# Masks of the triangular inverses and the scan's state additions from VectorE to GpSimd; the first transposed inverse as a copy of a product

### What does this kernel compute?

```python
def rwkv7_step(state, inp):
    r_t, w_t, k_t, v_t, kk_t, a_t = inp
    sa = jnp.einsum('bhvk,bhk->bhv', state, -kk_t)
    state = (state * w_t[:, :, None, :] + sa[..., None] * (kk_t * a_t)[:, :, None, :]
             + v_t[..., None] * k_t[:, :, None, :])
    y = jnp.einsum('bhvk,bhk->bhv', state, r_t)
    return state, y
```

### What was edited?

1. The 24 masks are multiplied on GpSimd instead of DVE. GpSimd takes mask 0 and mask 1 at step 0, and mask n + 1 at step n. From mask 6 on it waits for G n-2, which read the same buffer of `mb`; masks 2 to 5 wait for the eye-add that read it.
2. At level 0, G n takes `w` (the eye-add's result) instead of `mb`, so its product is already the transposed `mb + eye`. ACT copies it straight into `z`, and the four DVE additions into `z` fall away. G 0 to G 3 now wait for the eye-add (`s_wv`), no longer for the mask (`s_mb`).
3. The scan's addition into `s1` is done on GpSimd in the chunks 0 to 6, and is left out in chunk 7, where nothing reads it.
4. Waits are adapted: D 4 waits for ACT's copies as before, and for nothing of DVE; the next state's scaling waits for the GpSimd addition that reads the old one.

```diff
@@ gpsimd
         for what, n, i in self.order:
+            if what == "level":
+                if n == 0:
+                    pool.wait_ge(self.i_sm, 16)
+                    pool.wait_ge(self.i_la, 16)
+                    pool.wait_ge(self.s_pc, 16)
+                    self.masked(pool, 0)
+                if n + 1 < 4 * self.levels:
+                    self.masked(pool, n + 1)
+            if what == "as" and n < NCH - 1:
+                pool.wait_ge(self.s_st, n + 1)
+                if n:
+                    pool.wait_ge(self.s_tmp, n)
+                self.nc.gpsimd.tensor_tensor(m.s1[:, :, :], m.s[:, n % 2, :, :], m.kv[:, :, n, :], ALU.add
+                                             ).then_inc(self.s_s1, 1)
@@ level_g
-        pe.wait_ge(self.s_mb, n + 1)
+        if lv:
+            pe.wait_ge(self.s_mb, n + 1)
+        else:
+            pe.wait_ge(self.s_wv, n + 1)
...
-        if lv:
-            pe.wait_ge(self.s_z, n - 3)
+        if lv >= 2:
+            pe.wait_ge(self.s_z, n - 7)
...
+                left = m.mb[rows, n % 2, c, :] if lv else m.w[rows, i, c, :]
@@ level_d
-            pe.wait_ge(self.s_z, n)
+            if n == 4:
+                pe.wait_ge(self.s_pc, 16)
+            else:
+                pe.wait_ge(self.s_z, n - 4)
@@ scalar
-                nc.scalar.activation(m.g[:, n % 2, :, :], b[n % 2][:, :].rearrange("p (c t) -> p c t", t=CH), ACT.Copy
+                out = m.g[:, n % 2, :, :] if n >= 4 else m.z[:, n, :, :]
+                nc.scalar.activation(out, b[n % 2][:, :].rearrange("p (c t) -> p c t", t=CH), ACT.Copy
@@ vector
                 if n == 0:
                     dve.wait_ge(self.s_pc, 16)
-                    self.masked(dve, 0)
                 if n >= 6:
                     self.update(dve, n - 2)
-                if n + 1 < 4 * self.levels:
-                    self.masked(dve, n + 1)
...
             if what == "as":
-                dve.wait_ge(self.s_st, n + 1)
-                nc.vector.tensor_tensor(m.s1[:, :, :], m.s[:, n % 2, :, :], m.kv[:, :, n, :], ALU.add).then_inc(self.s_s1, 1)
...
                 if n:
                     dve.wait_ge(self.s_y, n)
+                    dve.wait_ge(self.s_s1, n)
@@ masked
-        if n >= 2:
-            dve.wait_ge(self.s_lg, n - 1)
+        if n >= 6:
+            pool.wait_ge(self.s_lg, n - 1)
         if 2 <= n < 6:
-            dve.wait_ge(self.s_wv, n - 1)
-        self.nc.vector.tensor_tensor(m.mb[:, n % 2, :, :], m.abk[:, 0, i, :, :], self.mask(lv), ALU.mult).then_inc(self.s_mb, 1)
+            pool.wait_ge(self.s_wv, n - 1)
+        self.nc.gpsimd.tensor_tensor(m.mb[:, n % 2, :, :], m.abk[:, 0, i, :, :], self.mask(lv), ALU.mult).then_inc(self.s_mb, 1)
@@ update
-            dve.wait_ge(self.s_gc, n + 1)
-            nc.vector.tensor_tensor(m.z[:, i, :, :], m.g[:, n % 2, :, :], eye, ALU.add).then_inc(self.s_z, 1)
```

More of the change, by code:

```diff
@@ L1337, in level_g @@
             pe.wait_ge(self.s_gc, n - 1)
-        if lv:
-            pe.wait_ge(self.s_z, n - 3)
+        if lv >= 2:
+            pe.wait_ge(self.s_z, n - 7)
         for c in range(NCH):
             for rows in HALVES:
+                left = m.mb[rows, n % 2, c, :] if lv else m.w[rows, i, c, :]
                 rhs = m.z[rows, i, c, :] if lv else self.k["ident"][rows, rows]
-                mm = self.nc.tensor.matmul(self.b[n % 2][rows, CH * c:CH * c + CH], lhsT=m.mb[rows, n % 2, c, :], rhs=rhs,
-                                           start=True, stop=True)
+                mm = self.nc.tensor.matmul(self.b[n % 2][rows, CH * c:CH * c + CH], lhsT=left, rhs=rhs, start=True, stop=True)
         mm.then_inc(self.s_lg, 1)
@@ L1626, in mask, with masked @@
         return v.unsqueeze(1).broadcast_to([P, NCH, CH])
-    def masked(self, dve, n):
+    def masked(self, pool, n):
         m, lv, i = self.m, n // 4, n % 4
-        if n >= 2:
-            dve.wait_ge(self.s_lg, n - 1)
+        if n >= 6:
+            pool.wait_ge(self.s_lg, n - 1)
         if 2 <= n < 6:
-            dve.wait_ge(self.s_wv, n - 1)
-        self.nc.vector.tensor_tensor(m.mb[:, n % 2, :, :], m.abk[:, 0, i, :, :], self.mask(lv), ALU.mult).then_inc(self.s_mb, 1)
+            pool.wait_ge(self.s_wv, n - 1)
+        self.nc.gpsimd.tensor_tensor(m.mb[:, n % 2, :, :], m.abk[:, 0, i, :, :], self.mask(lv), ALU.mult).then_inc(self.s_mb, 1)
     def update(self, dve, n):
```

### Where does the old version spend its time?

The page is one execution under the profiler, slowest core; times in us unless marked ns, Lnnn a source line. Parts: engine busy times, 40 slices in busy tenths (PEclk is TensorE's granted clock), DMA queues, the critical chain, the costliest instruction groups (busy, mean ns, idle before and its releaser), DMA issues.

```text
span 1859.5 us, 28324 instructions
## 1 busy us (share of the span) xinstructions
PE 1774.6 (95%) x11768; PEld 1426.3 (77%) x11768; DVE 956.5 (51%) x1642; ACT 535.3 (29%) x1082; POOL 701.0 (38%) x333
## 2 busy tenths in 40 slices
PE   8999998999889989889999999999998999999999
PEld 5678777877766767767888888877786688888887
DVE  6676247666646355665656561133334366565411
ACT  3111113444323445543322220034223332222100
POOL 4343101000244132135655554452224475555542
PEclk9999999999899999999999999998999899999999
DMA  5222130000132321122332323221112123232332
GB/s 172 79 80 88 32 103 3 3 2 2 59 115 73 112 85 63 40 91 70 102 102 91 103 92 101 93 94 46 62 53 68 57 93 102 93 100 94 99 100 70
DMA packets 43505, 143.54 MB, mean 77 GB/s; under 512 B 5305, under 2 KB 7115, under 8 KB 43250
## 3 DMA queue, kind: packets, MB, share of 16 engines
q1 hardware_dynamic: 43378, 141.73, 23.3%
HBM read 139.07 MB, written 4.08 MB: 77 GB/s over the span
## 4 chain that ended last, share of the span: by engine, by line
PE 63%; DVE 5%; ACT 3%; issue 1%; POOL 1%; DVEq 0%; ACTq 0%; POOLq 0%
PE all_p_bank L206 19%; PE all_p_bank L207 18%; PE all_p_bank L208 18%; DVE l_sc L2478 1%; PE all_p_bank L2177 1%; PE all_p_bank L2390 1%; PE all_p_bank L2153 1%; DVE l_mx L2484 1%; PE all_p_bank L2419 0%; PE all_p_bank L2857 0%; PE all_p_bank L1904 0%; PE all_p_bank L2852 0%; DVE b_whi L180 0%; PE all_p_bank L2839 0%; POOL b_wlo L187 0%
## 5 line engine op out<-in xcount | busy, mean ns | idle before, releaser
L187 POOL TENSOR_TENSOR b_wlo<-b_raw,b_whi 128x1024 fp32r<-128x1024 f32 x238 | 580.6, 2443 | 782.7 <-DVE b_whi L180 778.8
L206 PE MATMUL all_p_bank<-b_hi,b_whi 128*128 128x512 f32 x1248 | 507.6, 407 | 11.4 <-issue 6.1
L207 PE MATMUL all_p_bank<-b_lo,b_whi 128*128 128x512 f32 x1248 | 489.6, 392 | 0.0
L208 PE MATMUL all_p_bank<-b_hi,b_wlo 128*128 128x512 f32 x1248 | 489.5, 392 | 0.0
L180 DVE CAST b_whi<-b_raw 128x1024 fp32r<-128x1024 f32 x238 | 186.2, 789 | 447.8 <-PE all_p_bank L208 430.3
L206 PEld LDWEIGHTS all_p_bank<-b_hi,b_whi 128*128 128x128 f32 x1248 | 236.5, 189 | 80.1 <-issue 25.4
L208 PEld LDWEIGHTS all_p_bank<-b_hi,b_wlo 128*128 128x128 f32 x1248 | 236.2, 189 | 51.0
L207 PEld LDWEIGHTS all_p_bank<-b_lo,b_whi 128*128 128x128 f32 x1248 | 236.5, 189 | 50.3 <-issue 5.1
L206 PE MATMUL all_p_bank<-f_mhi,b_whi 128*128 128x512 f32 x352 | 136.9, 389 | 0.0
L207 PE MATMUL all_p_bank<-f_mlo,b_whi 128*128 128x512 f32 x352 | 136.9, 389 | 0.0
L208 PE MATMUL all_p_bank<-f_mhi,b_wlo 128*128 128x512 f32 x352 | 136.9, 389 | 0.0
(11 more groups left out here) (452 smaller groups left out, 2667.1 us busy)
## 6 DMA issues: line engine op xcount, KB each, us to landing
b_raw<-in_w_up SPq DMA_DIRECT2D x88, 512.0 KB, 3.6
b_raw<-in_w_down SPq DMA_DIRECT2D x44, 512.0 KB, 3.7
b_raw<-in_w_in SPq DMA_DIRECT2D x32, 512.0 KB, 3.7
b_raw<-in_w_out SPq DMA_DIRECT2D x24, 512.0 KB, 3.7
b_raw<-in_w_gla SPq DMA_DIRECT2D x22, 512.0 KB, 3.6
b_raw<-in_w_diff SPq DMA_DIRECT2D x20, 512.0 KB, 3.7
b_raw<-in_w_mem SPq DMA_DIRECT2D x8, 512.0 KB, 3.8
all_x<-in_x SPq DMA_DIRECT2D x8, 256.0 KB, 5.4
```

What stands on the lines that cost most here:

```text
L187: self.nc.gpsimd.tensor_tensor(self.lo[:, n % SLOTS, :], self.raw[:, n % RAWS, :], self.hi[:, n % SLOTS, :].bitcast(F32), ALU.subtract).th ...
L206: nc.tensor.matmul(acc, lhsT=left[0], rhs=right[0], start=first, stop=False)
L207: nc.tensor.matmul(acc, lhsT=left[0], rhs=right[1], start=False, stop=False)
L208: return nc.tensor.matmul(acc, lhsT=left[1], rhs=right[0], start=False, stop=last)
```

### How fast was the old version?

| | us |
|---|---|
| runs shown: lowest, median, highest of 3 | 1857.23, 1861.16, 1862.93 |
| the profiled execution's own time | 1861.29 |
| its span in the trace | 1859.5 |
| PE busy in the span | 1774.6 (95%) |
| DVE busy | 956.5 (51%) |
| GpSimd busy | 701.0 (38%) |
| level steps 0 to 5 (G 0 to G 5), from the trace | 282.96 to 299.44 |
| level steps 6 to 23 | about 301 to 395 |
| scan | about 427 to 490 |

### What was expected?

The prediction took PE as the bound in steps 6 to 23 and the scan, but a chain of small steps at level 0. It summed 1861.29 + 5.1 - 1.1 = 1865.3 us, range 1859 to 1871.

### What happened to the run time?

The kernel needs nearly the same time, 0.44% more.

Six executions each: the change took 1868.17 us in the median (1866.06 to 1871.73), the kernel before 1860.2 (1857.23 to 1862.93). The ratio is 1.0044, with a 95% interval of 1.0030 to 1.0058: **slower by 0.44%, 8 us**. The profiled execution took 1871.73, 10.4 us more than that of before.

A forecast was written before the change was run, and what follows sets the result against it.

The forecast's parts named there:

- 0.60: Whole kernel: chance given to the prediction's own case, 1861.5 to 1867 us, all within 0.3% and so no change.
- the sum: Whole kernel: 1861.29 + 5.1 lost at level 0 - 1.1 gained = 1865.3 us, 0.2% slower.
- the clock rival: Level 0: granted clock stays at 0.50 for over two thirds of 284 to 304 us; 1870 us; chance 0.22.
- Level 0: First level: nothing covers GpSimd's masks, so E 4 starts at 306.2 instead of 301.08, 5.1 us late.
- the walk: Level 0: the chain of ropes, masks, eye-adds and G products followed at assumed prices, from 282.31 us to E 4 at 306.2.
- The gain of 0.7 us in steps 6 to 23: Steps 6 to 23: PE's two waits for z vanish because DVE writes z earlier without a mask ahead; at most 0.7 us.
- The 0.4 us of the scan's last chunk: Scan, chunk 7: s1 ahead of rhs is gone, so PE's 0.44 us idle ahead of the last u goes; 0.4 us gained.
- From E 4 on PE carries on as before: Behind level 0: PE is the bound again, so the 5.1 us lateness reaches the program's end whole.
- Masks at twice their price: Level 0: masks 0, 1, 3, 4 and 5 cost 2.5 us each on GpSimd, 6.0 us more; 1871 us; chance 0.06.
- every G waiting: All 24 masks: two buffers give no cover, each mask costs its full difference, 14 us; 1875 us; chance 0.05.
- DVE as a hidden bound: Steps 6 to 23: PE's busy rows hide waits, so 18 masks give 12 us back; 1854 us; chance 0.07.

The follow-up runs named there:

- the two delays: Kernel before, plus eight, then seven, extra multiplications on DVE ahead of mask 0, nothing moved to GpSimd: 1864.9 us (1.0048) and 1867.9 us (1.0031).
- delay again: Kernel before, plus seven extra multiplications on DVE one behind the other ahead of mask 0, written where mask 1 overwrites: 1867.9 us, ratio 1.0031.
- the kernels with 5.35 us of idle time: Kernel before with copied z, all masks on DVE, first level's masks and eye-adds paired at its start, no s1 in chunk 7; run twice: 1857.0, 1858.6 us.
- the first delay: Kernel before, plus eight extra multiplications on DVE ahead of mask 0, with results put into `z` and `av`: 1864.9 us, ratio 1.0048.
- copy only: Kernel before with the copied z alone (G of level 0 reads w, four z additions gone), all masks on DVE: 1860.2 us, ratio 1.0010.

### Why the prediction came out as it did

The time, 1868.2, lies inside the range and 2.9 us above the point; but 0.60 stood on no difference that can be told, and the kernel is slower by 0.44%: 8.0 us, where the sum had 4.0. That the range held is owed to its upper end, which the clock rival set.

*Level 0: right.* G 0 at 286.75 (forecast 286.75), G 3 at 297.88 (297.9), eye-add 3 held up to 1.74 us, mask rows of 1.26. G 5 came at 304.93 instead of 303.5: the clock was at 0.50 from 297.63 to 301.04, so that G 3 took 1.98 us and the swap behind it 1.73, where the walk had 1.15 and 1.12; D 4, which it had at the lower clock, came at the full one. So E 4 is 5.76 us late, where the term was 5.1. What the walk did not tell apart is that half of the new idle time is the copy's, which makes G wait for the eye-add; the run with the copy alone shows it.

*The gain of 0.7 us in steps 6 to 23: wrong.* PE's waits for z are there as before:

```profile
PE all_p_bank L1374 <- DVE l1z_z L1662: 0.7, 2, 0.5
```

Without a mask on DVE the two waits are the same, so it was not masks that held z up. The 0.4 us of the scan's last chunk were right: the last u follows the one before it after 6.2 us instead of 6.7.

*"From E 4 on PE carries on as before": the step that failed.* PE's products did keep their distances up to the scan. From there on PE's lateness is not a constant. Behind E 4 the change's PE is busy 4.4 us longer than before and idle 0.2 us longer; 2.8 us of that come in the one stretch of 1.2 GHz at the start of the scan. In the two delays it is busy 1.8 and 0.6 us less and idle 2.6 and 3.1 us less. The sum has no term for this: 8.0 measured, less 5.8 of the level, plus 0.4 of the last chunk, leaves 2.6 us. An estimate from the runs is near it: a mean clock of 0.9758 against 0.9777 is 0.0019 x 1860 = 3.5 us, which with 5.5 us of idle time and less 0.4 makes 8.6. But for "delay again" the same estimate gives 6.1 + 3.5 = 9.6, against 5.8 by the ratio and 6.9 by the medians, so it is no rule, and why the clock was lower stays open. The clock rival had this mechanism, but at the wrong place: 0.50 held for 10.2 of the 20 us from 284 to 304, not for two thirds, the clock came back at 290.80, in the middle of the level, and what was lost to it was lost behind the level. 0.22 for it was too little: the forecast's own point lay only 1.4 us under the 0.3% limit (1861.16 x 1.003 = 1866.7), and the upper end of its main case, 7.0 - 1.1 = 5.9 us, lay over the 5.6 us that it called no change.

*Masks at twice their price, every G waiting, DVE as a hidden bound: none.* A mask takes 1.27 us behind step 6, and GpSimd stood idle ahead of them:

```profile
POOL l1a_mb L1651 <- PE all_p_bank L1361: 57.4, 16, 5.5
```

So the rule of the Trainium skill ("GPSIMD Engine Reference", section 4.1, Engine selection), which gave 1875, holds for the price (1.27 to 0.68) and not for the time: with cover the masks cost PE no wait, and at level 0 even 1.26 us a mask will do when the masks stand ahead of the rope.

### What carries over to other kernels?

Work moved to an idle engine also moves into that engine's queue: look at what stands ahead of it there and when that gets its input, before comparing speeds. When an operation is saved by reading a later result (here w instead of mb), price the later result for each consumer. And where PE is the bound, do not expect the time to move by the wait alone: between the kernels with 5.35 us of idle time and those with 11.6 there are 6.3 us of idle time and, by the ratios, some 11 us of time, but the two delays of 5.5 and 6.1 us cost 5.6 and 6.9 us by their medians. The idle time of a stretch is the steadier measure of an edit.

### What was not expected of the hardware?

PE's idle time of a kernel's level repeats from execution to execution to 0.01 us (11.62 and 11.63, 5.35 twice, 9.00, 9.00 and 9.01), but what follows it does not: executions of the kernel before had a mean clock from 0.973 to 0.980 and times from 1855 to 1871. At the ends of the table the clock goes with the idle time: the kernels with 11.6 us or more have a mean of 0.9757 to 0.9759, those with 5.4 us or less 0.9785 to 0.9789. Between them it does not: "copy only", at 9.00 us, has 0.9785, more than the kernel before at 6.08.

What a late E 4 has become by the end of the program differs as much. Against the profiled execution of before, 5.8 us became 10.4 in the change and 1.4 in the first delay, and the 2.1 us of "copy only" became 1.2 us of lead. The steps lie near stretches of 1.2 GHz that differ, and in part in waits of later layers, such as the one for `l_sc`, which is 0.8 us in "copy only" too. Why an idle time at 285 us should move the clock hundreds of microseconds later was not settled.
